# Expert weights staged in six 1 MB halves in place of three 2 MB pieces

**Profile.** How to read it: one execution, slowest core, us unless ns; L and a number is a source line. 1 busy time by engine, 2 the same in 40 slices (tenths; PEclk the granted TensorE clock), 3 DMA queues, 4 the chain that set the end, 5 groups by cost and what they waited for, 6 DMA issues and landing times.

```text
span 1265.2 us, 16518 instructions
## 1 busy us (share of the span) xinstructions
PE 1208.4 (96%) x5844; PEld 506.9 (40%) x5845; DVE 448.4 (35%) x848; ACT 152.8 (12%) x266; POOL 752.0 (59%) x788
## 2 busy tenths in 40 slices
PE   4999999899999999999999999999999999999997
PEld 2434888764333333333333333333333333333332
DVE  4177331736524223323333222223232233333223
ACT  3131211542001000001000000001000000010001
POOL 4000420110268868888888888888887788888840
PEclk9989999999999999999999999999999999999999
DMA  9588522337799989999999999999999899999993
GB/s 320 231 332 348 215 73 76 133 102 270 289 425 427 430 340 429 428 427 429 428 427 430 430 426 429 429 427 428 429 429 426 354 426 430 429 426 429 429 427 148
DMA packets 43352, 454.32 MB, mean 359 GB/s; under 512 B 5896, under 2 KB 8008, under 8 KB 15168
## 3 DMA queue, kind: packets, MB, share of 16 engines
q1 hardware_dynamic: 40688, 447.77, 84.8%
q0 software_dynamic: 2640, 6.23, 1.7%
HBM read 452.52 MB, written 1.46 MB: 359 GB/s over the span
## 4 chain that ended last, share of the span: by engine, by line
PE 48%; DMA 33%; POOL 10%; issue 4%; DVE 3%; SPq 1%; ACT 0%; POOLq 0%; DVEq 0%; ACTq 0%
DMA pf<-in_w_gate_up 32%; PE bank L1353 14%; POOL ring L568 10%; PE bank L1380 8%; PE bank L920 6%; PE bank L974 5%; PE bank L1272 3%; PE bank L1177 2%; PE bank L1332 2%; PE bank L842 1%; DMA ring<-in_w_mod 1%; PE bank L1290 1%; PE bank L1367 1%; PE bank L1162 1%; PE bank L1085 1%
## 5 line engine op out<-in xcount | busy, mean ns | idle before, releaser
L1353 PE MATMUL bank<-ring,pf 128*64 128x512 f32 x2176 | 477.6, 593 | 21.6 <-POOL ring L568 20.8
L568 POOL COPY ring<-pf 128x1024 f32<-128x1024 f32 x232 | 231.8, 1042 | 95.4 <-DMA pf<-in_w_gate_up 77.5
L1353 PEld LDWEIGHTS bank<-ring,pf 128*64 128x64 f32 x2176 | 154.1, 137 | 325.1 <-issue 275.7
L568 POOL COPY ring<-hA 128x1024 f32<-128x1024 f32 x236 | 237.3, 1049 | 73.7 <-DMA hA<-in_w_gate_up 42.8
L568 POOL COPY ring<-gB 128x1024 f32<-128x1024 f32 x236 | 235.9, 1043 | 49.3 <-DMA gB<-in_w_gate_up 24.6
L1380 PE MATMUL bank<-ring,modrow 128*64 128x512 f32 x1088 | 248.1, 597 | 0.0
L1851 DVE TENSOR_SCALAR pf<-bank 128x512 f32<-128x512 f32 x34 | 23.5, 692 | 384.0 <-PE bank L1353 384.0
L1380 PEld LDWEIGHTS bank<-ring,modrow 128*64 128x64 f32 x1088 | 79.0, 136 | 137.5 <-issue 133.4
L802 ACT ACTIVATE sS<-pf 128x512 f32<-128x512 f32 x34 | 21.4, 630 | 878.5 <-DVE pf L1851 878.5
L1272 PE MATMUL bank<-cB,pf 128*64 128x512 f32 x280 | 76.8, 629 | 1.2 <-DVE pf L1822 1.2
L920 PE MATMUL bank<-hA,ring 128*128 128x512 f32 (+1 forms) x192 | 70.8, 525 | 0.0
(11 more groups left out here) (343 smaller groups left out, 933.1 us busy)
## 6 DMA issues: line engine op xcount, KB each, us to landing
pf<-in_w_gate_up SPq DMA_DIRECT2D x58, 2048.0 KB, 10.3
hA<-in_w_gate_up SPq DMA_DIRECT2D x30, 2048.0 KB, 10.3
gB<-in_w_gate_up SPq DMA_DIRECT2D x30, 2048.0 KB, 10.3
hA<-in_w_down SPq DMA_DIRECT2D x29, 2048.0 KB, 10.3
gB<-in_w_down SPq DMA_DIRECT2D x29, 2048.0 KB, 10.3
ring<-in_w_mod SPq DMA_DIRECT2D x24, 1024.0 KB, 12.3
ring<-in_w_gate_up SPq DMA_DIRECT2D x10, 2048.0 KB, 9.1
ring<-in_w_in SPq DMA_DIRECT2D x12, 1024.0 KB, 9.4
```

What stands on the lines that cost most here:

```text
L568: nc.gpsimd.tensor_copy(pair(i)[:, cols], stage[s][:, cols]).then_inc(exp_loaded[i], 4)
L1353: last = mm(b[64 * half:64 * half + 64, :], xg[:, k, :], w[:, col + 512 * half:col + 512 * half + 512], start=(first and k == 0), stop=(k ...
```

**Timings so far.**

| | us |
|---|---|
| median of 3 runs | 1265.55 |
| lowest, highest | 1264.07, 1269.84 |
| the profiled execution's own time | 1266.92 |
| its span in the profile | 1265.2 |
| TensorE busy (matmul) | 1208.4 (96%) |
| GpSimd busy | 752.0 (59%) |
| VectorE busy | 448.4 (35%) |
| SyncE's DMA queue, share of 16 engines | 84.8% |

**Computes.**

```python
logits = (h @ w_router + b_router).astype(jnp.float32)
top_val, top_idx = lax.top_k(logits, TOP_K)          # 4 of 32
gates = jax.nn.softmax(top_val, axis=-1)
...
def expert_block(args):                              # tokens grouped by expert
    e, toks, wts = args
    xb = h_pad[toks]
    gu = xb @ w_gate_up[e] + b_gate_up[e]            # 1024 -> 2048
    gate, up = gu[:, :D_FF], gu[:, D_FF:]
    gate = jnp.minimum(gate, SWIGLU_LIMIT)
    up = jnp.clip(up, -SWIGLU_LIMIT, SWIGLU_LIMIT)
    glu = gate * jax.nn.sigmoid(SWIGLU_ALPHA * gate)
    y = ((up + 1.0) * glu) @ w_down[e] + b_down[e]   # 1024 -> 1024
    return y * wts[:, None]
...
out = x + g2 * sum over the four experts of each token; rmsnorm(out, final_norm)
```

**Modification.** The three stages of 2 MB are used as six halves of 1 MB, with a semaphore for each. Experts 2 to 30 are loaded by half pieces, with rows of 8 KB in place of 16 KB; SyncE issues the load of a half once the two copies out of it are done; GpSimd copies a half once that half has landed. The number of copies, the bytes, the ring, what TensorE waits for, and the loads of experts 0, 1 and 31 are as before.

```diff
-        staged = [sem(f"pair{i}_staged") for i in range(NPAIR)]
+        staged = [sem(f"stage{n}_filled") for n in range(2 * NSTAGE)]
...
+            def staged_half(i, h, gate_up, down):
+                src = gate_up[i] if i < GPAIR else down[i - GPAIR]
+                cols = slice(UNIT * h, UNIT * (h + 1))
+                sp.dma_start(stage[i % NSTAGE][:, cols], src[:, cols]).then_inc(staged[(2 * i + h) % (2 * NSTAGE)], 16)
...
             for i in range(NPAIR):
-                if 0 < i < NSTAGE:
-                    sp.wait_ge(exp_loaded[i - 1], 32)
-                elif i:
-                    sp.wait_ge(exp_loaded[i - NSTAGE], 48)
-                staged_unit(i, i % NSTAGE, GU[2], DN[2], staged[i])
+                for h in range(2):
+                    if 0 < i < NSTAGE:
+                        sp.wait_ge(exp_loaded[i - 1], 24 + 8 * h)
+                    elif i:
+                        sp.wait_ge(exp_loaded[i - NSTAGE], 40 + 8 * h)
+                    staged_half(i, h, GU[2], DN[2])
             with sp.Fori(3, NE - 1) as e:
                 g, d = dyn(e)
                 for i in range(NPAIR):
-                    if i < NSTAGE:
-                        sp.wait_ge(exp_loaded[i + NSTAGE], 16 * e)
-                    else:
-                        sp.wait_ge(exp_loaded[i - NSTAGE], 16 * (e + 1))
-                    staged_unit(i, i % NSTAGE, g, d, staged[i])
+                    for h in range(2):
+                        if i < NSTAGE:
+                            sp.wait_ge(exp_loaded[i + NSTAGE], 16 * e - 8 + 8 * h)
+                        else:
+                            sp.wait_ge(exp_loaded[i - NSTAGE], 16 * e + 8 + 8 * h)
+                        staged_half(i, h, g, d)
...
-            def unstage(i, s, last):
+            def unstage(i, s, last, landed=None):
                 for c in range(4):
+                    if c % 2 == 0 and landed is not None:
+                        turn, n = divmod(2 * i + c // 2, 2 * NSTAGE)
+                        pool.wait_ge(staged[n], landed + 16 * turn)
                     if c == 0:
                         pool.wait_ge(S["half_used"], NPAIR * last + (i + 1))
...
-                    pool.wait_ge(staged[i], 16 * (e - 1))
-                    unstage(i, i % NSTAGE, last)
+                    unstage(i, i % NSTAGE, last, 32 * (e - 2) + 16)
```

**Forecast.** The prediction took the kernel to be bound by the DMA transfer rate where the change acts. Shorter rows cost +10 us and two savings gave back 4, so +6 us; the likeliest time was put slightly below, 1271 us, range 1262 to 1280.

**Outcome.** Run time stayed within half a per cent, up by 0.31%.

The changed kernel takes 1269.16 us in the median of 20 runs (1267.41 to 1274.38), the kernel before 1265.72 us beside it. The ratio is 1.0031, with a 95% interval of 1.0020 to 1.0041: 2.5 to 5.2 us slower, 3.9 us at the ratio. The prediction had 1271 us.

A forecast was written before the change was run, and what follows sets the result against it.

The forecast's parts named there:

- the margin given for the last stretch: From 968 us to the end: TensorE has 2.5 us to spare per expert, and slower loads take some 0.5 of it.
- The kernel is bound by the transfer rate where the change acts: Staged experts' steady stretch: DMA engines fully busy at 428 GB/s, so more and finer stages can't lift the rate.
- The rate falls by 1.4 to 2.3%: Staged loads with 8 KB rows: rate some 1.8% lower over roughly 590 us in which bytes set the end, +10 us.
- The straight line through 16 KB and 4 KB rows: A straight cost per row drawn from 428 and 411 GB/s, putting 8 KB rows near 422.
- The 418 GB/s: Rate of units with 8 KB rows before the expert stage, at full DMA share, read in a short window.
- Finer stages save 2 us: Two savings of 2 us each: last passage to TensorE at 968 us, and the load resuming behind the first two-job expert.
- The last stretch stays with TensorE: From 968 us to the end, TensorE still sets the time despite slower loads; no added time forecast.
- The other side: Long streams of 8 KB rows run at 428 GB/s, only the savings remain, 1261 us; no separate chance given.
- The sum: Whole kernel: +10 us for slower rows less 4 us of savings, +6 us; likeliest time put slightly below, 1271 us.

**Why the prediction was right.**

The time came 2 us below the likeliest one. The mechanism was right; two terms were mis-sized, and the margin given for the last stretch was read the wrong way round.

The main cause of the measured +0.3% is the shorter rows. With each 2 MB piece loaded as one load of 8 KB rows and all else as before but the order of the rows, the stream fell from 428 to 422 GB/s and the kernel took 1276.5 us, ratio 1.0104; with two loads per piece, the rate was again 422 and the ratio 1.0085. The changed kernel has the same rate and a ratio of 1.0031: its finer stages give back some 7 us of the 10 that the rows cost, as the kernel with the same loads and whole stages shows (1276.1 us, 6.9 us more than the changed one).

- *The kernel is bound by the transfer rate where the change acts, and more stages can't lift it.* Right. From 500 to 900 us the DMA share was 1.01 in both. The chain runs through loads and copies from about 340 to 433 us before and to 431 after, and again, from 483 before and 508 after, up to 968 and 970.
- *The rate falls by 1.4 to 2.3%, some 1.8%, over 590 us, for +10 us.* Right in kind. That the 10 us were met is in part luck: the period of three 2 MB pieces went from 14.69 to 14.91 us, 1.5% and not 1.8%, and the kernel with slow rows and whole stages lost 8.8 us in its loading stretches, which made up 604 us of the kernel before; the other 1.2 us came in the last stretch, where nothing was forecast. (The stretches that the prediction names, up to 433 us from 340.75 and 483 to 968, add up to 577 us, not 590.) The straight line through 16 KB and 4 KB rows had put 8 KB rows near 422 GB/s, which is what came. The 418 GB/s came from a window of three microseconds, and two windows close to it, from 108 and from 117 us, read 421 and 426.
- *Finer stages save 2 us at the last passage to TensorE and 2 us behind the first two-job expert.* Both are there, 1.9 and 2.0 us. The term was too small, 4 us where 7.0 were measured, since it left out two places. The chain passes to TensorE twice, and the first passage, near 433 us, is earlier by two copies as well (2.0 us).
- *The last stretch stays with TensorE, as it has 2.5 us to spare per expert and loses 0.5 of it.* It stayed with TensorE in the changed kernel, 297.4 us before and 297.5 after, because an expert with two jobs had put it behind, as the prediction says. But the 2.5 us are not time to spare. An expert's loads take that much longer than its job on TensorE, 29.4 us against 26.9, so TensorE catches up on the loads by 2.5 us per expert, and by some 2.9 with the slower rows (29.8 against 26.9). Before, some 3.8 us of this lead were left at the last staged expert, and as much in the changed kernel. With the slower rows and whole stages it was used up and the stretch grew by 1.2 us; finer stages save that too, the other place left out.
- *The other side, 8 KB rows at full rate, some 1261 us.* It didn't come. Two kernels that differ from the one before only in the load, one of 8 KB rows and one of 4 KB rows, moved 422 and 410 GB/s from 500 to 900 us.
- *The sum.* +6 us with a likeliest time of 1271; measured +3.9 us at the ratio and 1269.2, and in the traces +3.0 us from the first staged load on. The difference is the saving that was sized at 4 us and measured 7.

What stays open is a part of the size: the run with one load of 8 KB rows was slower by a ratio of 1.0085 to 1.0122, 10.8 us or more, and its trace accounts for 9.8 us from the first staged load on. Finer stages without the shorter rows weren't tried, so their worth of 7 us is shown only beside 8 KB rows; the 1.2 us of it in the last stretch are there only because the rows are slow.

**What to carry to other kernels.**

Where a stream of weights fills the DMA engines for hundreds of microseconds, cutting a load along its rows makes them shorter and is paid on every byte, here 1.5% at 8 KB and 4.6% at 4 KB; what a finer stage gives is gained once per place where the chain changes hands or a stall ends, here about 2 us each. Count these places in the chain before the change, and set them against the length of the stream. Look also at why a stretch is set by another engine. Where that engine is the faster one and only behind by a fixed amount, work out how much of the loads' lead is left at the end of the stretch, since a slower stream uses it up.

**What the runs showed of the hardware.**

In a stream that kept the 16 engines full, a 2 MB piece took 4.90 us with rows of 16 KB, 4.97 with 8 KB and 5.12 with 4 KB. If the rows are spread evenly over the 16 engines, each has 8 more for every 128, and by this estimate a row costs about 9 ns of its engine beside its bytes (0.073 us over 8, 0.223 us over 24). The Trainium skill, page DMA: Bandwidth & Descriptors, section Bandwidth, has about 10.5 ns per packet from a transfer of 4 KB in 64 packets. The estimate is of the same size, a little lower, though it is what a row adds to a full stream and not the time of a packet in a short transfer. A second load, with its own 16 completion packets, cost nothing that the stream shows: 422 GB/s with one load per 2 MB and with two.

A piece split by partitions, 0 to 63 and 64 to 127, moved 219 GB/s in place of 428 at a DMA share of 1.01, though both halves were issued within 1.12 us of each other. The kernel took 2074.5 us in the median of four runs, and 1921.3 in the fastest. The Trainium skill, page SBUF — State Buffer, section Door 1, has partitions 0 to 63 on eight of the sixteen DMA ports of the memory and 64 to 127 on the other eight. By that rule a load of one half can use half of the ports, and the halved rate agrees with it. In this run two such loads, one behind the other in the same queue, didn't fill each other's gap. TensorE was busy there for 276.7 of the 400 us from 500 to 900, with waits of up to 5.9 us for the copies, and its granted clock was 0.83 of 2.4 GHz in the mean, where the kernel before was busy for 386.9 us and had 1.00.
